# The inverse root of the query and key norms: from a ScalarE square root and a VectorE reciprocal to one GpSimd power

**Trace summary.** The page is one execution under the profiler, slowest core; times in us unless marked ns, Lnnn a source line. Parts: engine busy times, 40 slices in busy tenths (PEclk is TensorE's granted clock), DMA queues, the critical chain, the costliest instruction groups (busy, mean ns, idle before and its releaser), DMA issues.

```text
span 1936.7 us, 38744 instructions
## 1 busy us (share of the span) xinstructions
PE 1905.3 (98%) x11398; PEld 1681.6 (87%) x11398; DVE 1371.5 (71%) x2966; ACT 1105.8 (57%) x2138; POOL 712.7 (37%) x552
## 2 busy tenths in 40 slices
PE   8999999999999999999999999999999999999998
PEld 5879999999998888878888899999999888888886
DVE  5655897788887666676646549968888876666665
ACT  4635555666665555555556445556666555555554
POOL 5441796766750000010054518866766400000000
PEclk9999999999999999999999999999999999999999
DMA  6235455444445567555543355554444456555554
GB/s 213 87 105 175 154 179 182 151 141 141 141 141 189 190 227 234 187 174 174 195 136 93 110 173 165 182 180 147 141 141 141 151 185 195 195 191 191 193 195 152
DMA packets 91076, 321.37 MB, mean 166 GB/s; under 512 B 10368, under 2 KB 10880, under 8 KB 90752
## 3 DMA queue, kind: packets, MB, share of 16 engines
q1 hardware_dynamic: 91008, 320.51, 51.1%
HBM read 319.43 MB, written 1.05 MB: 165 GB/s over the span
## 4 chain that ended last, share of the span: by engine, by line
PE 94%; DVE 2%; ACT 1%; issue 1%; POOL 1%; DMA 0%; SPq 0%; DVEq 0%; POOLq 0%; ACTq 0%
PE ps L907 15%; PE ps L979 12%; PE ps L981 12%; PE ps L982 12%; PE ps L909 8%; PE ps L927 6%; PE ps L896 5%; PE ps L895 5%; PE ps L894 5%; PE ps L865 2%; PE ps L868 2%; PE ps L867 2%; PE ps L689 1%; PE ps L544 1%; PE ps L879 1%; PE ps L680 1%
## 5 line engine op out<-in xcount | busy, mean ns | idle before, releaser
L1411 POOL TENSOR_TENSOR tab_lo<-raw,tab_hi 128x512 fp32r<-128x512 f32 x416 | 534.8, 1295 | 274.4 <-PE ps L909 97.3
L1917 DVE TENSOR_TENSOR tab_lo<-raw,tab_hi 128x512 fp32r<-128x512 f32 x512 | 355.4, 695 | 261.3 <-ACT tab_hi L1319 257.7
L907 PE MATMUL ps<-x_hl,tab_hi 128*128 128x512 f32 x1280 | 464.3, 403 | 0.0
L1224 ACT ACTIVATE tab_hi<-raw 128x512 fp32r<-128x512 f32 x504 | 316.2, 629 | 254.1 <-PE ps L909 126.3
L979 PE MATMUL ps<-tab_lo,w_hi 128*128 128x512 f32 x1024 | 399.8, 390 | 0.4 <-DVE w_lo L1956 0.4
L982 PE MATMUL ps<-tab_hi,w_lo 128*128 128x512 f32 x1024 | 398.5, 389 | 0.0
L981 PE MATMUL ps<-tab_hi,w_hi 128*128 128x512 f32 x1024 | 398.5, 389 | 0.0
L1319 ACT ACTIVATE tab_hi<-raw 128x512 fp32r<-128x512 f32 x512 | 319.4, 624 | 100.4 <-PE ps L982 99.5
L909 PE MATMUL ps<-x_hl,tab_lo 128*128 128x256 f32 x1280 | 358.0, 280 | 0.0
L907 PEld LDWEIGHTS ps<-x_hl,tab_hi 128*128 128x128 f32 x1280 | 240.7, 188 | 51.2
L909 PEld LDWEIGHTS ps<-x_hl,tab_lo 128*128 128x128 f32 x1280 | 241.8, 189 | 0.0
(11 more groups left out here) (217 smaller groups left out, 3052.1 us busy)
## 6 DMA issues: line engine op xcount, KB each, us to landing
raw<-tab_u SPq DMA_DIRECT2D x256, 512.0 KB, 3.3
raw<-tab_v SPq DMA_DIRECT2D x256, 512.0 KB, 3.3
raw<-w_proj SPq DMA_DIRECT2D x64, 512.0 KB, 3.7
raw<-w_proj SPq DMA_DIRECT2D x16, 384.0 KB, 3.3
work<-cdft SPq DMA_DIRECT2D x12, 256.0 KB, 5.6
work<-sub_keys SPq DMA_DIRECT2D x2, 1024.0 KB, 4.8
work<-cfilter SPq DMA_DIRECT2D x6, 256.0 KB, 4.9
work<-pmat SPq DMA_DIRECT2D x4, 304.0 KB, 4.7
```

What stands on the lines that cost most here:

```text
L907: mm(ps[:, s, :], hi, x_hl[:, 4 * h + k, :, :].rearrange("p a t -> p (a t)"), start=(h + k == 0), stop=False, skip_group_check=True)
L1224: fn(half(tab_hi, s, h), half(raw, s, h), ACT.Copy).then_inc(hi_done.sem, 1)
L1411: tt(half(tab_lo, s, h), half(raw, s, h), half(tab_hi, s, h).bitcast(F32), ALU.subtract).then_inc(lo_pool.sem, 1)
L1917: v.tensor_tensor(half(tab_lo, s, h), half(raw, s, h), half(tab_hi, s, h).bitcast(F32), ALU.subtract).then_inc(lo_dve.sem, 1)
```

**Old kernel.**

- time, median of 3: 1936.97 us (1935.4 to 1938.5)
- the profiled execution's own time: 1938.5 us
- its span: 1936.7 us
- busy: PE, DVE, ACT, POOL: 98%, 71%, 57%, 37%
- granted TensorE clock, mean: 0.998
- matmuls of a channel tile (24), start to start: 0.12 us
- table load of ScalarE ahead of the Exp warm-up, per layer: 1.28 us
- square root on 20 columns (ACT), reciprocal (DVE): 0.22 us, 0.27 us
- small VectorE multiply-add (128x2): 0.15 us
- from the end of a lower half to TensorE's first matmul (layer 1, tile 8): 0.14 us

**Computes.**

```python
D_MODEL, SEQ, DEPTH = 1024, 256, 2
HEAD_DIM, ATTN_HEADS, ATTN_KV_HEADS, EPS = 64, 8, 2, 1e-6

def rmsnorm(x, g):
    xf = x.astype(jnp.float32)
    y = xf * lax.rsqrt(jnp.mean(xf * xf, axis=-1, keepdims=True) + EPS)
    return (y * g.astype(jnp.float32)).astype(x.dtype)

def attention_group(q, k, v, q_g, k_g, cos, sin):
    q = apply_axial_rope(rmsnorm(q.reshape(B, L, ATTN_HEADS, HEAD_DIM), q_g), cos, sin)
    k = apply_axial_rope(rmsnorm(k.reshape(B, L, ATTN_KV_HEADS, HEAD_DIM), k_g), cos, sin)
...
    def block(qi):
        s = jnp.einsum('bqgrd,bkgd->bgrqk', qi, k).astype(jnp.float32) * scale
        p = jax.nn.softmax(s, axis=-1).astype(v.dtype)
        return jnp.einsum('bgrqk,bkgd->bqgrd', p, v)
...
    for l in range(DEPTH):
        h = rmsnorm(x, norm1_g[l])
        p = h @ w_in[l]
        a = attention_group(p[..., :o_k], p[..., o_k:o_v], p[..., o_v:o_h],
                            q_norm_g[l], k_norm_g[l], cos, sin)
```

**Modification.** The square root on ScalarE and the reciprocal on VectorE go. VectorE adds the epsilon to the sums of squares, in a step of its own behind the sums, and GpSimd raises the 20 columns to the power -1/2, between the lower parts of tiles 9 and 10. On ScalarE the warm-up of the square root goes too, and the warm-up of Exp moves ahead of the upper parts of tiles 10 and 11.

```diff
-        qk_mean = sig("qk_mean", TB)
-        qk_sqrt = sig("qk_sqrt", 1)
+        qk_mean = sig("qk_mean", TB + 1)
         qk_root = sig("qk_root", 1)
...
                     fn(rope[:, start:start + cols], ps[:, 4 + 2 * b + h, 0:cols], ACT.Square).then_inc(qk_sq.sem, 1)
-                fn(small[:, 46:47], ones[:, 0:1], ACT.Sqrt)
-                upper(10, 0)
-                upper(10, 1)
-                act.wait_ge(*at(qk_mean, l, TB))
-                fn(ms20, ss20, ACT.Sqrt, bias=HEAD * EPS).then_inc(qk_sqrt.sem, 1)
                 fn(small[:, 45:46], neg_half, ACT.Exp)
-                upper(11, 0)
-                upper(11, 1)
+                for n in (10, 11):
+                    upper(n, 0)
+                    upper(n, 1)
                 act.wait_ge(*at(rope_done, l, 1))
                 act.wait_ge(*at(qk_root, l, 1))
...
                 for n in range(A0, A0 + DT):
                     lower(n, 0)
                     lower(n, 1)
+                    if n == A0 + 1:
+                        pool.wait_ge(*at(qk_mean, l, TB + 1))
+                        tt(r20, ms20, neg_half.broadcast_to([P, 20]), ALU.pow).then_inc(qk_root.sem, 1)
...
                     v.tensor_reduce(ss20[:, 10 * b:10 * b + 10], rope3[:, b, :].rearrange("p (n d) -> p n d", d=HEAD),
                                     AX.X, ALU.add).then_inc(qk_mean.sem, 1)
+                dve.wait_ge(*at(qk_mean, l, TB))
+                v.tensor_scalar(ms20, ss20, HEAD * EPS, None, ALU.add).then_inc(qk_mean.sem, 1)
                 turned(with_keys)
-                dve.wait_ge(*at(qk_sqrt, l, 1))
-                v.reciprocal(r20, ms20).then_inc(qk_root.sem, 1)
                 turned(queries)
```

**Effect.** The kernel now needs 0.55% more time.

| | before | after |
|---|---|---|
| time, median | 1937.55 us (1935.4 to 1938.5, 4 runs) | 1947.39 us (1946.42 to 1948.11, 4 runs) |
| ratio, with its 95% interval | | 1.0055 [1.0043, 1.0067] |
| span of the profiled execution | 1936.7 us | 1946.8 us |
| busy: PE, DVE, ACT, POOL | 1905.3, 1371.5, 1105.8, 712.7 us | 1908.7, 1370.7, 1105.8, 719.0 us |

What follows compares the result with a forecast made beforehand. The prediction took the chain through GpSimd's lower halves, which TensorE waits for, to set the end. Stalls of 0.9 and 1.4 us add 2.3 us: 1937.0 + 2.3 = 1939.3 us, range 1937.2 to 1943.2.

Steps and rivals of the forecast that it cites:

- Where the change acts: In each layer's channel projection, TensorE reaches tile 10 at 59.4 and 1016.9 us and waits for its lower half from GpSimd.
- What it takes from ScalarE and VectorE: A 0.2 us root, 0.2 us warm-up, wait under 1 us and 0.27 us reciprocal, none on the chain that sets the end.
- The term that was mis-sized: the power: On GpSimd before tile 10's lower half, after the head sums: estimated at 1.2 us for 20 columns.
- The prediction's stalls of 0.9 and 1.4 us: TensorE restarts at tile 10 at 60.3 against 59.4 and 1018.3 against 1016.9 us; 2.3 us in sum, little absorbed.
- The way to slower that the prediction named: Power works column by column, 3 us for 20; each stall grows 1.8 us, time about 1943 us; slower overall had 0.35.

**Why the prediction was wrong.**

The main cause: the power on 20 columns takes 3.54 us of GpSimd, in line ahead of a lower half that TensorE waits for. With a product of 0.22 us in its place (which leaves the normalisation out) and all else of the change kept, the kernel took 1939.6 us instead of 1947.4 us, a ratio of 1.0008 [0.9998, 1.0017] to the kernel before. Of the 10.2 us that the traces lose, 7.4 us are TensorE's wait for the power and 2.8 us are a lower TensorE clock behind that wait.

- **Where the change acts: right.** The prediction said that TensorE would stand before the third channel tile for its lower half. It did, for 3.17 us in layer 0 and 3.66 us in layer 1.
- **What it takes from ScalarE and VectorE is worth nothing: right.** ScalarE lost its square root, its warm-up and a wait, VectorE its reciprocal. With the product in place of the power the kernel kept all these savings and was not faster than before (1939.6 us, against 1937.2 us of the kernel before beside it).
- **The term that was mis-sized: the power.** The prediction put it at 1.2 us for 20 columns, an estimate beside two older powers that took 0.77 us for one column and 0.69 us for two. Those rows could not tell a fixed price from one by columns. Measured: 1.17 us for 5 columns, 1.96 us for 10 and 3.54 us for 20. That is 0.38 us and 0.158 us for each column (1.96 - 1.17 = 0.79 for 5, 3.54 - 1.96 = 1.58 for 10). The 2.3 us that were missing enter each layer's stall in full. The prediction's stalls of 0.9 and 1.4 us become 3.2 and 3.7 us with the right price, 7.0 us in sum. With the clock held up by matmuls in the gap, the trace shows 3.44 + 3.91 = 7.4 us. Most of the difference is that the prediction had TensorE start the tile at 59.4 and 1016.9 us, where the trace of the kernel before has 59.20 and 1016.76 us.
- **The term that was missing: TensorE's clock.** The prediction put nothing for it. Behind stalls of 3.17 and 3.66 us the granted clock went to 1.2 GHz for most of the next tile, whose matmuls then came every 0.21 us instead of 0.12. The tile took 4.46 and 4.31 us. With 28 matmuls of zeros in the gap the clock stayed at 2.4 GHz and it took 2.98 us in both layers. That is 1.48 + 1.33 = 2.8 us. Stall and clock make 7.4 + 2.8 = 10.2 us, which is the 10.2 us that the traces differ by behind this place, and the medians differ by 9.8 us.
- **The way to slower that the prediction named was the right one, and priced short.** It had the power go by columns at 3 us for 20, and the time at about 1943 us. The columns cost 3.54 us, and the clock was not in it.
- **Was it the place?** With the power one tile later the kernel took 1947.4 us. TensorE then waited 2.94 and 3.08 us for the keys scaled by the root, which its key transposes read, and the clock fell all the same. At either place the 3.54 us stand between the sums and work that TensorE is about to need. The route before had 0.22 us of square root and 0.27 us of reciprocal there.

The Trainium skill, "GPSIMD Engine Reference", section "Elementwise — side-by-side cycle accounting", has a two-input elementwise operation at about 2.6 cycles of 1.2 GHz an element. The subtractions of the kernel before come near it: 1.295 us for 512 columns and 1.059 us for 384 make 1.8 ns a column, or 2.2 such cycles. The power at 158 ns a column, some 190 such cycles, is far outside it, so that figure can't be taken for this operation.

The Trainium skill, "TensorE: Matmul & The Clock Gate", section "Terms", states the penalty of a throttled stretch as its length times one minus the ratio of the clocks. In layer 0 the granted clock summed over 62 to 66 us is short by 0.26 + 0.50 + 0.50 + 0.45 = 1.7 us, which is the estimate by that rule. The tile lost 1.48 us against the run with the filled gap, somewhat less, because at 2.4 GHz its matmuls come every 0.12 us, which is more than half of the 0.21 us at 1.2 GHz.

Left open: with the power on 10 and 5 columns the timed executions had a median of 1943.4 us and ranged from 1940.4 to 1946.8 us, where the traced one shows 3.4 us of delay and no fall of the clock in the stretches behind its stalls. That is 2.8 us more than the delay gives over the 1937.2 us of the kernel before. It may be falls behind these stalls in executions without a trace; no run shows it. It may as well be falls elsewhere, which come and go between executions of the same place: with the product in place of the power the traced execution had one between 33 and 41 us, ahead of the change, and took 1942.8 us, while the kernel before had none there, and the fall that the kernel before has at 118 to 122 us is missing in the trace with 10 and 5 columns. The kernel with the product, which hardly stalls, has a median 1.6 us above what its delay gives, too.

**What to carry to other kernels.**

Before a small operation is moved to another engine, find its price at the width that it will have, on that engine; two narrow rows of the same operation didn't give it here, and one run at two more widths did. Price it against the slack of what stands behind it in that engine's order: here GpSimd was only just ahead of TensorE, so every microsecond came through. And where a forecast leaves TensorE idle for about 3 us, add what the clock takes behind it; here that was 1.3 to 1.5 us a stall.

**What the runs showed of the hardware.**

- A power on GpSimd costs 0.38 us and 0.158 us for each column of 128 partitions (5, 10 and 20 columns on one line, 1.17, 1.96 and 3.54 us). Two columns, 0.69 us, lie on that line too; one column, 0.77 us, does not. A product on 20 columns took 0.22 us.
- Matmuls that write zeros into a bank of running sums kept the granted clock at 2.4 GHz through the wait, without delaying the work behind as long as they ended first: 28 of them, in 3.0 us. Each float32 call of 128x128 was executed as two matmuls of 0.107 us.
- The granted clock fell behind idle times of 2.94, 3.08, 3.17 and 3.66 us, and not, in the one traced execution, behind 1.29 and 1.61 us. It fell late in the wait or just behind it: in layer 0 of the changed kernel it was still 1.00 from 61 to 62 us, with the matmuls back at 61.80, and 0.50 from 63 us on; in layer 1 it was 0.50 at 1025.2 us, with the matmuls back only at 1025.39.
- The length of one idle time does not tell alone. In the kernel before the clock was also down from 118 to 122 us, about an idle time of 1.30 us behind 16 matmuls of one column each, and again from 1077 to 1081 us. Each of the two was short by 1.7 us, and so were the falls at the same work after the change.
